# Normalising a kernel's retention heads in two parts inside the last attention chunk, and moving the last pair's first scores behind the second output block

## The chip, the cores and the metric

The kernel runs on the 8 cores of one Trainium2 chip, as one program per core. The metric is the device time in microseconds of the slowest core. A core has five engines that run at the same time and meet at semaphores: PE (TensorE, matmuls), DVE (VectorE), ACT (ScalarE), POOL (GpSimd) and SP (SyncE, which here issues every DMA).

## The reference, cut to what matters

One layer of a streaming encoder on 1024 prompt frames and 32 sample frames, model width 1024. Half of the mixer is retention (4 heads of width 128), half is attention over selected keys (8 heads of width 64, in 4 pairs):

```python
o_r, s_new = retention_chunkwise(q_r, k_r, v_r, s0, ret_block)
# retention_output: GroupNorm over each head, gain, swish gate
mu = jnp.mean(o, axis=-1, keepdims=True)
var = jnp.mean(jnp.square(o - mu), axis=-1, keepdims=True)
on = ((o - mu) * lax.rsqrt(var + NORM_EPS)).reshape(B, T, RET_WIDTH) * gn_gain
y_r = jax.nn.silu(g) * on
y_a = sparse_attend(q_a, k_all, v_all, q_i, ki_all, w_i, pos, topk)
mix = jnp.concatenate([y_r, y_a], axis=-1)
x = x + jnp.einsum('btm,md->btd', mix, w_out)
x = x + sq_relu_mlp(rms_norm(x, norm2), w_up, w_down)
y = rms_norm(x, norm_final)
```

The norm of a retention head needs that head's output alone. The output projection w_out needs all of `mix`, but a sum over its rows can be taken in any order.

## The kernel before, in words

Each core owns 128 prompt frames and 4 sample frames. It projects keys and values of all frames itself, in chunks of 256 columns of w_in ("A" 0 to 3 for the attention pairs, "R" 0 to 3 for the retention heads). A chunk is nine tiles of frames: 0 to 6 the other cores' prompt frames, 7 its own, 8 the sample frames. Products on split values (high and low part) go to three PSUM banks in turn; `TILE_USES` numbers these uses.

The order of all work is one list, `TL`, that `timeline()` writes; each engine walks it and takes the items that it has code for, so an item's place sets its place in every queue. `product(item)` appends an item and moves a clock by one; `later(k, item)` appends it once k more products have passed. SP walks the same list for its transfers.

In the last attention chunk, A 3, a tile `("A", 3, t)` passes through these steps. PE makes the product (L1292; for tile 8 a short pick of rows, L1306), ACT copies it out of PSUM into one of four slots `z_tiles` (L981), POOL rotates the keys (L805 to L807). `ahl` makes the high parts of keys and values on ACT and the low parts on DVE (L815, L816). `kt` turns the keys on PE (L1447) into a bank that ACT copies out. A slot is free for the next tile but three once its low parts are made. `("cache", 3, "v")` splits the cached values in two slots (ACT L981, DVE L1844).

The retention heads: `rf1` to `rf3` finish one head; the last of them reads it out of PSUM on DVE (L1900) with its mean and variance. `("rn", 0)` takes the square roots on ACT (L1182), for which ACT loads a table, and `("rn", 1)` normalises and gates all four heads on DVE (L1920, L1925). `("mix", 0)` turns the four heads on PE (L1313, 8 turns) once every tile has been copied out, DVE multiplies them by the gain into `x_mixed` (L1931), and ACT adds the three finished attention pairs (L981).

Then come eight output blocks `("part", b)`: PE multiplies seven of the eight row groups of `x_mixed` by w_out (L1570), DVE adds the block to x (L1938), for which x must have been loaded. The attention of the last pair runs between the blocks, in three steps: head 0 and head 1 over the prompt keys and the sample frames. Of each step `qk` is the scores (PE L1471, DVE L1833 the mask, ACT L1149 the exponential), `tr` turns them (PE L1313, ACT, DVE L1856), `pv` multiplies by the values (PE L1504, L1509), and after a step's last `pv` the row sums are turned (L1313) and ACT and DVE finish the head (L981, L1866 to L1870). A step's first `pv` waits for the head before it (`y_att`). At last `("O", j)` multiplies the eighth row group (L1579) when the last pair is done and all eight blocks are added, and the up (U) and down (D) projections follow (L1281).

## Time and profile before

| | |
|---|---|
| median of 3 runs | 573.83 us (571.81 to 608.53) |
| profiled execution | 573.21 us |
| span of its slowest core, 1 | 571.4 us |
| spans of the cores | 564.6 to 571.4 us |
| busy on core 1 | PE 507.0, DVE 247.3, ACT 215.3, POOL 215.5 us |
| chain that ended last | PE 70%, POOL 8%, ACT 7%, DVE 6% |

The span is the time from a core's first instruction to its last. The profiled execution's own time is 1.8 us longer than that of its slowest core. Instructions are named by line, engine and operation, written tensor first: `x_mixed<-psum,gn_cols`. A matmul of full float values shows two records, so an output block of seven has 14. PEld is the loading of weights into PE and overlaps with PE. Clock 1.00 is the full TensorE clock, 2.4 GHz, and 0.50 is 1.2 GHz.

### The profile page before, as it was taken

What the parts mean: (1) busy time and instruction counts of PE and PEld (TensorE: products, weight loads), DVE (VectorE), ACT (ScalarE), POOL (GpSimd) and SP (SyncE); (2) the same over time, 40 slices, a digit from 0 to 9 for tenths busy, and PEclk for the clock granted to TensorE, in tenths of its full rate; (3) what the DMA queues carried; (4) which work ended last, traced back from release to release, by engine and by line L of the source; (5) the groups of instructions that cost most, each with busy time, mean ns of one, the idle gap of its engine ahead of it and who ended that gap; (6) DMA issues with size and microseconds to landing.
All of it is one profiled execution on the core that took longest, in us unless ns stands there. A gap on an engine that the chain in (4) does not pass through costs nothing.

```text
span 571.4 us, 10336 instructions; the slowest of 8 cores (564.6 to 571.4 us)
## 1 busy us (share of the span) xinstructions
PE 507.0 (89%) x3982; PEld 461.3 (81%) x3982; DVE 247.3 (43%) x590; ACT 215.3 (38%) x492; POOL 215.5 (38%) x362
## 2 busy tenths in 40 slices
PE   3547989799999599899889999999699999999994
PEld 2344967699989399699669979999588999999994
DVE  2374576999999515334433343125445111000002
ACT  3527567344342425534573574325333110100002
POOL 0452162897886763757625553223200000000000
PEclk9866988979999889999998999999688999999998
DMA  8967302202020230221240130071397999985000
GB/s 239 315 184 250 117 1 76 75 2 75 0 88 2 73 111 2 75 79 47 87 149 1 42 95 2 3 237 48 99 311 285 267 335 372 296 281 200 1 1 38
DMA packets 17392, 70.87 MB, mean 124 GB/s; under 512 B 3856, under 2 KB 6808, under 8 KB 10688
## 3 DMA queue, kind: packets, MB, share of 16 engines
q1 hardware_dynamic: 17344, 70.22, 37.9%
q8 instruction: 32, 0.52, 0.4%
q14 instruction: 16, 0.13, 0.1%
HBM read 68.44 MB, written 1.76 MB: 123 GB/s over the span
## 4 chain that ended last, share of the span: by engine, by line
PE 70%; POOL 8%; ACT 7%; DVE 6%; issue 4%; DMA 4%; SPq 1%; ACTq 0%; POOLq 0%; DVEq 0%
PE psum L1292 30%; PE psum L1281 21%; POOL w_split L1236 3%; PE psum L1313 3%; DMA idx_score<-in_xT_other 3%; PE psum L1366 3%; PE psum L1570 2%; PE psum L1471 2%; PE psum L1504 2%; ACT w_split L981 1%; PE psum L1415 1%; PE psum L1447 1%; DVE x_split L1741 1%; DVE w_split L1747 1%; DMA x_in_more<-in_xT_other 1%
## 5 line engine op out<-in xcount | busy, mean ns | idle before, releaser
L1292 PE MATMUL psum<-w_split,x_split 128*128 128x256 f32 x1344 | 183.2, 294 | 0.2
L1292 PEld LDWEIGHTS psum<-w_split,x_split 128*128 128x128 f32 x1344 | 172.7, 196 | 1.9 <-ACT att_qT L981 0.7
L1236 POOL TENSOR_TENSOR w_split<-w_raw,w_split 128x256 fp32r<-128x256 f32 x76 | 59.8, 820 | 30.9 <-ACT w_split L981 30.5
L981 ACT ACTIVATE z_tiles<-psum,rms 128x256 f32<-128x256 f32 (+1 forms) x64 | 30.3, 474 | 107.9 <-PE psum L1292 95.2
L805 POOL TENSOR_TENSOR rope_tmp<-z_tiles,sin 128x128 f32<-128x128 f32 (+1 forms) x64 | 31.0, 485 | 97.4 <-ACT z_tiles L981 96.2
L1281 PE MATMUL psum<-h,w_late 128*128 128x132 f32 x512 | 62.3, 283 | 0.0
L1281 PEld LDWEIGHTS psum<-h,w_late 128*128 128x128 f32 x512 | 61.1, 192 | 0.0
L1292 PE MATMUL psum<-w_split,own_split 128*128 128x256 f32 x336 | 48.0, 302 | 12.2 <-POOL w_split L1236 6.9
L1281 PE MATMUL psum<-u,w_late 128*128 128x132 f32 x512 | 57.8, 276 | 0.0
L1281 PEld LDWEIGHTS psum<-u,w_late 128*128 128x128 f32 x512 | 57.7, 190 | 0.0
L1292 PEld LDWEIGHTS psum<-w_split,own_split 128*128 128x128 f32 x336 | 45.0, 205 | 13.6 <-issue 13.6
L1636 DVE TENSOR_SCALAR_CACHE_REDUCE mask_bias<-idx_score,select_state 128x1024 bf16<-128x1024 f32 (+1 forms) x35 | 43.6, 1250 | 1.2
L807 POOL TENSOR_TENSOR z_tiles<-z_tiles,rope_tmp 128x128 f32<-128x128 f32 (+1 forms) x64 | 32.3, 504 | 5.0
L806 POOL TENSOR_TENSOR z_tiles<-z_tiles,cos 128x128 f32<-128x128 f32 (+1 forms) x64 | 31.0, 484 | 5.0
L1716 DVE SCALAR_TENSOR_TENSOR u_relu<-psum,rstd_mid 128x264 f32<-128x264 f32 x16 | 6.9, 433 | 49.5 <-PE psum L1281 49.2
L1964 DVE TENSOR_TENSOR x<-psum,x 128x264 f32<-128x264 f32 x4 | 1.7, 433 | 55.9 <-PE psum L1281 55.9
L985 ACT ACTIVATE u<-u_relu 128x264 f32<-128x264 f32 x16 | 6.8, 425 | 49.8 <-DVE u_relu L1716 49.8
L981 ACT ACTIVATE w_split<-w_raw 128x2048 fp32r<-128x2048 f32 (+1 forms) x14 | 25.4, 1813 | 0.0
L815 DVE TENSOR_TENSOR att_k_split<-z_tiles,att_k_split 128x128 fp32r<-128x128 f32 (+1 forms) x27 | 10.1, 374 | 34.2 <-ACT att_v_split L981 34.0
L1207 ACT ACTIVATE x_sq<-psum 128x768 f32<-128x768 f32 (+3 forms) x4 | 2.4, 589 | 58.5 <-PE psum L1313 58.5
L1856 DVE TENSOR_TENSOR att_pT<-psum,att_pT 128x512 fp32r<-128x512 f32 (+2 forms) x24 | 11.9, 506 | 22.9 <-ACT att_pT L981 22.8
L1271 PEld LDWEIGHTS psum<-att_sample_qT,ident_r 128*128 128x128 f32 x109 | 21.7, 199 | 0.0
(230 smaller groups left out, 765.5 us busy)
## 6 DMA issues: line engine op xcount, KB each, us to landing
w_late<-in_w_chunks SPq DMA_DIRECT2D x36, 1024.0 KB, 9.8
w_raw<-in_w_chunks SPq DMA_DIRECT2D x15, 1024.0 KB, 5.8
x_in_more<-in_xT_other SPq DMA_DIRECT2D x5, 512.0 KB, 10.4
heads_out<-in_x_other SPq DMA_DIRECT2D x4, 512.0 KB, 7.0
x_rows<-in_x_other SPq DMA_DIRECT2D x3, 512.0 KB, 7.4
w_raw_more<-in_w_chunks SPq DMA_DIRECT2D x1, 1024.0 KB, 14.7
idx_score<-in_xT_other SPq DMA_DIRECT2D x2, 512.0 KB, 11.5
z_tiles<-in_cache_kT SPq DMA_DIRECT2D x4, 256.0 KB, 2.7
```

What stands on the lines that cost most here:

```text
L805: chain(eng.tensor_tensor(b, exchanged(v), s, ALU.mult))
L806: chain(eng.tensor_tensor(flat_d, flat_x, tab(c, r, 2 * heads, half), ALU.mult))
L807: return eng.tensor_tensor(dst, dst, tmp, ALU.add)
L981: return act.activation(out, in_, ACT.Copy, scale=scale)
L1236: ins = pool.tensor_tensor(lo, raw(c)[:, i, 0:w], hi.bitcast(F32), ALU.subtract)
L1271: pe.matmul(out, ident_r[:, 0:r], qsT[:, 0, 0, OWN_S:2 * OWN_S], start=False, stop=False)
L1281: ins = pe.matmul(banks[:, b, 0:OWN], w[:, k, b * P:(b + 1) * P], moving(k), start=first and k == 0, stop=last and k == KT - 1)
L1292: ins = pe.matmul(ps[0:r, bank, 0:w], tile_split(t, a, k), halves[:, b, k, 0:w], start=q == 0, stop=q == len(passes) - 1)
L1313: return pe.transpose(out, src, ident[0:r, 0:r])
L1366: ins = pe.matmul(ps[0:TAIL, n % 3, 0:OWN if own else w], split(c)[:, a, k, 0:TAIL], xq[:, k, b, :] if own else hl[:, b, k, first:first + ...
L1636: return dve.tensor_scalar(view(bias, k), view(score, k), one(thr, k).bitcast(F32), float(KMAX - TOPK[k]), op, ALU.add, accum_out=one(cnt, k))
L1856: ins = dve.tensor_tensor(pT[0:kr, 1, j:j + nt, 0:LINES[k]], src, pT[0:kr, 0, j:j + nt, 0:LINES[k]].bitcast(F32), ALU.subtract)
```

## The change

The four heads are put in two parts, `NORMED`: heads 0 to 2, and head 3. Square roots and scaling of part 0 come before head 3 has been finished; those of part 1 after tile 6. The turns become two items `("mix", 0)` and `("mix", 1)`, after tiles 6 and 8, which use the three PSUM banks in turn like products; the gain is applied by ACT as the scale of its copy out of PSUM, and DVE's multiply goes. Output blocks wait for the last of these copies. Adding a block to x is an item of its own, `("px", b)`, due 2.5 products after its block. The last pair gets its own places: its first scores come behind the second block, later steps come closer together, and the sample step's scores come earlier. The key turn of tiles 6 and 7 comes one product earlier.

```diff
+NORMED = (range(0, RET_HEADS - 1), range(RET_HEADS - 1, RET_HEADS))
...
-            later(ST_LAG if kind == "R" else KT_LAG, ("st" if kind == "R" else "kt", n, t))
+            later(ST_LAG if kind == "R" else KT_LAG - (n == 3 and t in (6, T_OWN)), ("st" if kind == "R" else "kt", n, t))
...
-        for n, (qk, tr, pv) in enumerate(((2, (4, 5), (5, 6)), (3, (6, 7), (7, 8)), (6, (8,), (9,)))):
+        steps = ((2, (4, 5), (5, 6)), (3, (6, 7), (7, 8)), (6, (8,), (9,)))
+        if p == PAIRS - 1:
+            steps = ((2, (4, 4.9), (5, 5.9)), (3, (5.8, 6.8), (6.9, 7.9)), (4.95, (7.5,), (7.95,)))
+        for n, (qk, tr, pv) in enumerate(steps):
...
-    later(6.2, ("rn", 0))
-    later(7.2, ("rn", 1))
+    for half, k in ((0, 4.2), (1, 7.2)):
+        later(k, ("rn", half, 0))
+        later(k + 1, ("rn", half, 1))
+        later(k + 3 - half, ("mix", half))
...
-    product(("mix", 0))
     for b in range(KT):
+        later(2.5, ("px", b))
         product(("part", b))
...
-TILE_USES = places("tail", "R", "A", "Q", "pt", "sm")
+TILE_USES = places("tail", "R", "A", "Q", "pt", "sm", "mix")
...
                 elif kind == "mix":
-                    act.wait_ge(mix_turned, 1)
-                    act.wait_ge(y_att, STEP[(PAIRS - 1, 0)])
-                    for k in range(2):
-                        ins = copy(xm[:, 4:7, QC[k]], pairs_out(k))
-                    ins.then_inc(mix_act, 1)
+                    act.wait_ge(mix_turned, item[1] + 1)
+                    act.wait_ge(gain_in, 16)
+                    for i, h in enumerate(NORMED[item[1]]):
+                        ins = copy(xm[:, h, :], ps[:, (TILE_USES[item] - 1) % 3, i * OWN:(i + 1) * OWN], gcol[:, h:h + 1])
+                    ins.then_inc(z_read, 1)
+                    if item[1] == 0:
+                        act.wait_ge(y_att, STEP[(PAIRS - 1, 0)])
+                        for k in range(2):
+                            ins = copy(xm[:, 4:7, QC[k]], pairs_out(k))
+                        ins.then_inc(mix_act, 1)
...
                 elif kind == "mix":
-                    pe.wait_ge(z_read, len(TILE_USES))
-                    pe.wait_ge(y_ret, 2)
-                    for f in range(4):
-                        turn(ps[:, 0, f * P:(f + 1) * P], y[:, 0, f * P:(f + 1) * P], P)
-                        ins = turn(ps[:, 2, f * OWN_S:(f + 1) * OWN_S], y[0:OWN_S, 1, f * P:(f + 1) * P], OWN_S)
+                    n = TILE_USES[item] - 1
+                    bank_ready(n)
+                    pe.wait_ge(y_ret, 2 * item[1] + 2)
+                    for i, f in enumerate(NORMED[item[1]]):
+                        turn(ps[:, n % 3, i * OWN:i * OWN + P], y[:, 0, f * P:(f + 1) * P], P)
+                        ins = turn(ps[:, n % 3, i * OWN + P:(i + 1) * OWN], y[0:OWN_S, 1, f * P:(f + 1) * P], OWN_S)
                     ins.then_inc(mix_turned, 1)
                 elif kind == "part":
...
                     pe.wait_ge(mix_act, 1)
-                    pe.wait_ge(mix_dve, 1)
+                    pe.wait_ge(z_read, len(TILE_USES))
...
-                elif kind == "mix":
-                    dve.wait_ge(gain_in, 16)
-                    dve.wait_ge(mix_turned, 1)
-                    for cols, src in ((slice(0, P), ps[:, 0, :]), (slice(P, OWN), ps[:, 2, 0:4 * OWN_S])):
-                        w = cols.stop - cols.start
-                        ins = dve.tensor_tensor(xm[:, 0:4, cols], src.rearrange("p (k c) -> p k c", k=4),
-                                                gcol[:, :].rearrange("p (k a) -> p k a", a=1).broadcast_to([P, 4, w]), ALU.mult)
-                    ins.then_inc(mix_dve, 1)
-                elif kind == "part":
+                elif kind == "px":
                     b = item[1]
-                    dve.wait_ge(product, PRODUCTS[item])
+                    dve.wait_ge(product, PRODUCTS[("part", b)])
                     dve.wait_ge(x1_in, 16)
                     dve.tensor_tensor(x1[:, b, :], ps[:, PART_BANKS[b % 4], 0:OWN], x1[:, b, :], ALU.add).then_inc(x1_part, 1)
```

The orders below name the instructions as they stand in a queue. First PE from tile 7's product to the first output block, before:

```order
L1292 MATMUL psum<-w_split,own_split 128x256 x13
L1271 MATMUL psum<-att_sample_qT,ident_r 128x4
L1292 MATMUL psum<-w_split,own_split 128x256 x11
L1447 MATMUL psum<-ident_r,att_k_split 128x128 x2
L1306 MATMUL psum<-small_groups,consts 32x256
L1447 MATMUL psum<-ident_r,att_k_split 128x128 x2
L1313 MATMUL psum<-consts,heads_out 128x128
L1313 MATMUL psum<-consts,heads_out 128x4
...
L1447 MATMUL psum<-ident_r,att_k_split 128x128 x2
L1570 MATMUL psum<-x_mixed,w_late 128x132 x7
```

and with the change, from the end of tile 6's product:

```order
L1308 MATMUL psum<-w_split,x_split 128x256 x11
L1329 MATMUL psum<-consts,heads_out 128x128
L1329 MATMUL psum<-consts,heads_out 128x4
...
L1463 MATMUL psum<-ident_r,att_k_split 128x128 x2
L1308 MATMUL psum<-w_split,own_split 128x256 x13
...
L1463 MATMUL psum<-ident_r,att_k_split 128x128 x2
L1322 MATMUL psum<-small_groups,consts 32x256
L1329 MATMUL psum<-consts,heads_out 128x128
L1329 MATMUL psum<-consts,heads_out 128x4
L1463 MATMUL psum<-ident_r,att_k_split 128x128 x4
L1587 MATMUL psum<-x_mixed,w_late 128x132 x7
```

Three heads' turns now stand ahead of tile 7's product and one head's behind tile 8's pick; two key turns stand ahead of the first block.

PE at the end of the last pair, from the seventh output block to the product of the last row group, before:

```order
L1570 MATMUL psum<-x_mixed,w_late 128x132 x7
L1504 MATMUL psum<-att_pT,att_v_split 128x256 x4
L1313 MATMUL psum<-consts,att_rden 64x128
L1313 MATMUL psum<-consts,att_probs 128x8 x4
L1313 MATMUL psum<-consts,att_probs 32x8
L1570 MATMUL psum<-x_mixed,w_late 128x132 x7
L1504 MATMUL psum<-att_pT,att_v_split 128x8 x5
L1509 MATMUL psum<-att_pT,att_v_split 128x8 x5
L1313 MATMUL psum<-consts,att_rden 64x8
L1579 MATMUL psum<-x_mixed,w_late 128x132 x8
```

and with the change, from the eighth block on:

```order
L1587 MATMUL psum<-x_mixed,w_late 128x132 x7
L1329 MATMUL psum<-consts,att_probs 128x8 x4
L1329 MATMUL psum<-consts,att_probs 32x8
L1520 MATMUL psum<-att_pT,att_v_split 128x256 x4
L1329 MATMUL psum<-consts,att_rden 64x128
L1520 MATMUL psum<-att_pT,att_v_split 128x8 x5
L1525 MATMUL psum<-att_pT,att_v_split 128x8 x5
L1329 MATMUL psum<-consts,att_rden 64x8
L1596 MATMUL psum<-x_mixed,w_late 128x132 x8
```

The last output block stood between the turns of the sample step and its value products (`128x8`); now the value products of head 1 and the turn of its row sums stand there.

DVE from head 3's finish on, with the change (before, all four heads stood in one piece behind `att_kT` and one more pair of low parts):

```order
L1901 TENSOR_TENSOR att_probs<-psum,consts 128x128
L1902 TENSOR_TENSOR att_probs<-psum,consts 32x4
L1908 SCALAR_TENSOR_TENSOR att_probs<-att_probs,psum 128x128
L1909 SCALAR_TENSOR_TENSOR att_probs<-ret_s,psum 128x128
L825 TENSOR_TENSOR att_k_split<-z_tiles,att_k_split 128x128
L826 TENSOR_TENSOR att_v_split<-z_tiles,att_v_split 128x2x64
L1938 TENSOR_SCALAR heads_out<-heads_out,ret_mv,ret_rs 128x128 x3
L1938 TENSOR_SCALAR heads_out<-heads_out,ret_mv,ret_rs 4x128 x3
L1944 TENSOR_TENSOR heads_out<-heads_out,gate 128x384
L1944 TENSOR_TENSOR heads_out<-heads_out,gate 4x384
L1917 COPY heads_out<-psum 128x128
```

Scaling and gate of three heads stand ahead of head 3's read-out (`COPY`).

## Rows read from the trace of the kernel before

**Rows 1.** Span and mean granted TensorE clock, from the list of all cores.

```profile
core 3: 564.6 us, clock 0.954
```

**Rows 2.** Chain that ended last, core 1, 394 to 409 us: start, length, engine and line.

```profile
397.70 2.86 DVE heads_out L1920 x8
...
400.59 1.28 DVE heads_out L1925 x2
...
402.33 0.38 PE psum L1447 x2
...
404.42 0.48 ACT z_tiles L981
...
404.94 2.48 PE psum L1313 x8
...
407.52 0.78 DVE x_mixed L1931 x2
```

**Rows 3.** Stretches, core 1: us, busy PE, PEld, DVE, ACT, POOL; clock, DMA share, GB/s.

```profile
401.00:405.00 4.00, 0.80 (x5) 0.28 (x3) 2.65 (x7) 1.73 (x6) 1.50 (x3) 0.91 0.00 0
405.00:418.00 13.00, 11.88 (x47) 9.94 (x47) 3.80 (x10) 4.76 (x12) 1.48 (x3) 0.50 0.65 193
418.00:434.00 16.00, 15.68 (x129) 14.35 (x128) 7.69 (x21) 5.60 (x13) 0.00 (x0) 1.00 0.98 325
434.00:438.00 4.00, 2.99 (x25) 2.83 (x24) 1.62 (x10) 0.18 (x1) 0.00 (x0) 1.00 0.86 354
438.00:442.00 4.00, 4.00 (x23) 4.00 (x23) 3.21 (x9) 2.04 (x5) 0.00 (x0) 0.57 0.35 121
```

**Rows 4.** Timeline of PE, core 1: start, length, line, what [idle before it].

```profile
408.44 3.42 PE L1570 MATMUL psum<-x_mixed,w_late 128*128 128x132 f32 x14 [0.60 <-DVE x_mixed L1931]
...
426.29 0.27 PE L1313 MATMUL psum<-consts,att_rden 128*64 128x128 f32 x1
...
437.49 0.38 PE L1579 MATMUL psum<-x_mixed,w_late 128*128 128x132 f32 x1 [1.01 <-DVE x_mixed L1870]
```

**Rows 5.** Timeline of ACT, core 1.

```profile
394.91 1.28 ACT L1182 ACT_TABLE_LOAD   x1
396.21 0.21 ACT L1182 ACTIVATE ret_rs<-ret_rs 128x4 f32<-128x4 f32 x1
...
402.37 0.48 ACT L981 ACTIVATE z_tiles<-psum,rms 128x256 f32<-128x256 f32 x1 [2.90 <-DVE att_v_split L816]
...
407.45 0.63 ACT L981 ACTIVATE x_mixed<-heads_out 128x384 f32<-128x384 f32 x2 [1.89 <-PE psum L1313]
```

**Rows 6.** Timeline of DVE, core 1.

```profile
391.08 0.29 DVE L1900 COPY heads_out<-psum 128x128 f32<-128x128 f32 x1 [2.80 <-PE psum L1550]
...
412.87 0.29 DVE L1938 TENSOR_TENSOR x<-psum,x 128x132 f32<-128x132 f32 x1 [3.62 <-DMA x<-in_xT_own]
...
427.78 0.28 DVE L1870 TENSOR_TENSOR x_mixed<-heads_out,psum 64x128 f32<-64x128 f32 x1
```

**Rows 7.** Chain that ended last, core 1, 417 to 440 us.

```profile
418.06 1.14 PE psum L1471 x4
...
424.24 1.58 PE psum L1570 x14
...
435.06 0.63 PE psum L1504 x5
```

**Rows 8.** Busy time by stretch after another short pause, core 1.

```profile
76.00:81.00 5.00, 2.86 (x14) 1.91 (x12) 3.29 (x8) 3.31 (x8) 4.84 (x8) 0.90 0.00 0
81.00:84.00 3.00, 3.00 (x10) 2.35 (x9) 2.70 (x4) 2.10 (x4) 0.18 (x1) 0.59 0.02 5
```

**Rows 9.** The same two stretches on core 3.

```profile
76.00:81.00 5.00, 3.46 (x24) 2.50 (x28) 4.91 (x9) 3.81 (x9) 2.61 (x5) 1.00 0.00 0
81.00:84.00 3.00, 3.00 (x33) 2.59 (x26) 2.29 (x4) 1.15 (x3) 0.00 (x0) 1.00 0.41 87
```

**Rows 10.** Busy time by stretch, core 3, after its pause at 397 us.

```profile
401.00:408.00 7.00, 6.09 (x26) 4.83 (x26) 2.33 (x7) 2.02 (x9) 1.41 (x3) 0.55 0.59 203
```

More of the change, by code:

```diff
@@ L695, in tr_unit_tiles, with head_cols @@
             return key_tiles(kind)[4 * u:4 * u + 4] if kind == 0 else key_tiles(kind)
+        def head_cols(half):
+            return slice(NORMED[half].start, NORMED[half].stop)
         def heads_in(i):
@@ L964, in _ @@
                 if item == ("O", 3):
-                    sp.wait_ge(y_ret, 2)
+                    sp.wait_ge(y_ret, 2 * len(NORMED))
                     sp.dma_start(gfin[:, :], io["norm_final"].partition_broadcast(P)).then_inc(late_in, 16)
@@ L1179, in _ @@
                     ins.then_inc(f_kw, 1)
[L1180 to L1189 removed]
+                elif kind == "rn" and item[2] == 0:
+                    part = head_cols(item[1])
+                    act.wait_ge(n_rec, item[1] + 1)
+                    act.activation(rs[:, 2, 0, part], rs[:, 1, 0, part], ACT.Sqrt)
+                    act.activation(rs[0:OWN_S, 2, 1, part], rs[0:OWN_S, 1, 1, part], ACT.Sqrt).then_inc(n_rstd, 1)
+                elif kind == "mix":
+                    act.wait_ge(mix_turned, item[1] + 1)
[8 more added lines that the diff above has]
+                        ins.then_inc(mix_act, 1)
                 elif kind == "O":
@@ L1906, in _ @@
                     dve.wait_ge(f_read, n + 1)
-                elif kind == "rn" and item[1] == 0:
+                elif kind == "rn" and item[2] == 0:
+                    heads = head_cols(item[1])
                     for k in range(2):
-                        ins = dve.tensor_scalar(rs[0:M[k], 0, k, :], mv[0:M[k], k, :, 1], EPS, None, ALU.add)
+                        ins = dve.tensor_scalar(rs[0:M[k], 0, k, heads], mv[0:M[k], k, heads, 1], EPS, None, ALU.add)
                     chain(ins)
                     for k in range(2):
-                        ins = dve.reciprocal(rs[0:M[k], 1, k, :], rs[0:M[k], 0, k, :])
+                        ins = dve.reciprocal(rs[0:M[k], 1, k, heads], rs[0:M[k], 0, k, heads])
                     ins.then_inc(n_rec, 1)
                 elif kind == "rn":
-                    dve.wait_ge(n_rstd, 1)
+                    dve.wait_ge(n_rstd, item[1] + 1)
                     for k in range(2):
                         m = M[k]
-                        for h in range(RET_HEADS):
+                        for h in NORMED[item[1]]:
                             part = y[0:m, k, h * P:(h + 1) * P]
@@ L1922, in _ @@
                     dve.wait_ge(silu_done, 1)
+                    heads = head_cols(item[1])
                     for k in range(2):
-                        part = y[0:M[k], k, 0:GROUP]
-                        dve.tensor_tensor(part, part, gate[0:M[k], k, :], ALU.mult).then_inc(y_ret, 1)
-                elif kind == "mix":
-                    dve.wait_ge(gain_in, 16)
-                    dve.wait_ge(mix_turned, 1)
-                    for cols, src in ((slice(0, P), ps[:, 0, :]), (slice(P, OWN), ps[:, 2, 0:4 * OWN_S])):
-                        w = cols.stop - cols.start
-                        ins = dve.tensor_tensor(xm[:, 0:4, cols], src.rearrange("p (k c) -> p k c", k=4),
-                                                gcol[:, :].rearrange("p (k a) -> p k a", a=1).broadcast_to([P, 4, w]), ALU.mult)
-                    ins.then_inc(mix_dve, 1)
-                elif kind == "part":
+                        part = y[0:M[k], k, heads.start * P:heads.stop * P]
+                        dve.tensor_tensor(part, part, gate[0:M[k], k, heads.start * P:heads.stop * P], ALU.mult).then_inc(y_ret, 1)
+                elif kind == "px":
                     b = item[1]
-                    dve.wait_ge(product, PRODUCTS[item])
+                    dve.wait_ge(product, PRODUCTS[("part", b)])
                     dve.wait_ge(x1_in, 16)
```

6 lines of the change are left out of this document (1 added, 5 removed).

## The prediction

> **What bounds the kernel now.** I read the views in the order core list, chain, stretches, timelines, and everything below is on core 1, one of the two slowest, except where core 3 is named. The chain shows a strand that is not TensorE's: from 397.70 us eight TENSOR_SCALARs (2.86 us) and two gate multiplies (1.28 us) hold VectorE; the low parts of three key tiles stand behind them; ScalarE's copy of the last tile out of PSUM at 404.42 us waits for one of these; the turns of the retention heads (404.94 us) wait for that copy; and the first output block waits for VectorE's multiply behind the turns [rows 2]. PE is busy for only 0.80 of the 4 us from 401 us. The granted clock then stays at 0.50, the 1.2 GHz level, until 418 us (a mean of 0.91 over 401 to 405 us puts its fall at about 404.3 us, so the half level lasts 13.7 us) [rows 3]. What this level costs: an output block of 14 matmul records takes 3.42 us [rows 4] against 1.58 us at the full level (2.4 GHz) [rows 7]. From 418 us PE is busy 15.68 of 16 us at clock 1.00: the kernel is bound by PE there. At the end of the pair come small matmuls and 1.01 us of idling before the last row of heads is multiplied (437.49 us) [rows 4], and the clock falls once more, to a mean of 0.57 over 438 to 442 us [rows 3]. Behind that PE is busy to the end and waits for no weight. So a microsecond gained ahead of 437.49 us is one at the end, save what the clock takes back.
>
> **The change, part by part.**
>
> *Normalising three heads early.* VectorE's six TENSOR_SCALARs are 3/4 of 2.86 us = 2.1 us, and the two multiplies 3/4 of 1.28 us, about 1.0 us. They now stand ahead of head 3's read-out, where VectorE idles 2.80 us [rows 6]; 3.1 us against 2.80 delays that read-out, and the low parts behind it, by up to 1.1 us, because the block must first wait for ScalarE's Sqrt. The copy that needs their slot stands just ahead of the table load of 394.91 us [rows 5], about 0.5 us after the delayed low parts, so this costs PE nothing; if it did, at most those 1.1 us.
>
> *The table load.* It moves with the Sqrt. In the trace the load begins at 394.91 us and the Sqrt starts at 396.21 us, 1.30 us later [rows 5]. ScalarE idles for longer than that around the new place, and only VectorE's first block is behind it. I take 0. The Trainium skill (ScalarE: Activation LUTs, What ACT_TABLE_LOAD costs) adds a drain of about 1.38 us to each switch; the trace shows none behind this load, and by the page the block on VectorE would end 1.4 us later, which would still leave the sum as it is.
>
> *The last head and the turns.* In place of 4.14 us in one piece, VectorE has head 3 alone, a quarter, about 1.0 us with the multiply. It stands behind the low parts of the cached values. Three heads' turns go between two products of PE, where nothing is waited for; one head's turn is left. ScalarE takes over VectorE's multiply by the gain: three copies, then the three finished pairs (0.63 us [rows 5]), then two Sqrts. My estimate for the three, from that row's two copies, is 0.8 us, so ScalarE gains 1.8 us of work between 398.4 and 400.2 us. Before, it stood idle for 2.90 us just then [rows 5], so most of this is covered, but the high parts of the next tile slide from 398.4 to 400.5 us.
>
> *When the first output block starts.* I walk it: high parts and cached values on ScalarE to 401.6; low parts, cached low part and head 3 on VectorE to 403.6; low part of tile 6 to 404.1; ScalarE's copy of the last tile to 404.5; head 3's scaled copy to 404.9. The block starts at about 404.95 us in place of 408.44 [rows 4]: 3.5 us earlier. Bounds: 407 us if ScalarE's added work is not covered (2 us later), 402.7 us if nothing but PE were in the way.
>
> *From there to the output of the last row of heads, at the full clock.* Rows give 17.0 us from 418.06 to 435.06 us, with two later score products, six blocks, all turns and all value products but the last [rows 7]. Ahead of it stand two more blocks (2 x 1.65), one score product (1.14) and two key turns (0.35 each, near the 0.38 of [rows 2]): 5.1 us. Together 22.1 us. The first scores standing behind the second block cost nothing: PE works on in either order, and the exponentials have two blocks to hide in.
>
> *What the new order adds.* The last sample value product waits until VectorE has finished the step before it. That takes from the end of the row-sum turn (426.56 us [rows 4]) to the end of the last multiply (428.06 us [rows 6]), 1.5 us. Before, a whole output block lay in between; now nothing does. +1.5 us. The product itself and its turn last 1.43 us and the chain behind them 1.0 us, as now. VectorE then adds two output blocks to x, moved behind these operations, and the next product needs both: 2 x 0.29 us [rows 6], partly overlapped, +0.5 us. The moved additions have a good side too: the first no longer sits before the mask, waiting for the transfer of x, which ended at 412.87 us [rows 6]; on a path that PE bounds this is worth 0.
>
> *Sum at the full clock.* 404.95 + 22.1 + 1.5 + 1.43 + 1.0 + 0.5 = 431.5 us against 437.49: 6.0 us less.
>
> *The clock.* It is the largest term, and the trace decides it only by likeness. In the 5 us from 400 us PE would be busy for some 3.6 us: product 1.8, key turns 0.9, small product 0.6, head turn 0.3. After another short pause core 1 was busy for 2.86 of 5 us and ran at a mean of 0.59 for the next 3 us [rows 8]; core 3 with 3.46 of 5 us stayed at 1.00 [rows 9]. So a fall is about even on one core, and near certain on one of the slow ones. Its length: 13.7 us at most [rows 3]; core 3 had a mean of 0.55 over 7 us after the same pause [rows 10], and its span is 564.6 us [rows 1]; the 3 us of [rows 8] are the shortest. I take 5 us, between the two shorter, because no idle gap follows in which PE could be found waiting (before, it idled 0.60 us ahead of the first block [rows 4]). 5 us at half speed cost 2.5 us; bounds 0 and 6.8. At the end of the pair the quiet stretch grows by the 2.0 us above; the fall there, 3.4 us long before (0.57 over 4 us), may become some 5.5 us: +1.0 us, bounds 0 and 3.
>
> *Total.* -6.0 + 2.5 + 1.0 = -2.5 us. The profiled execution took 573.21 us (span 571.4 us and 1.8 us around it), so 570.7 us; it stands 0.6 us under the median of 573.83 us, to which the forecast is carried over: 571.2 us.
>
> **The rivals.** Times are against 573.8 us.
> - *B, the clock holds* in the first stretch on the slow cores: -6.0 + 1.0, 568.8 us; without the longer second fall 567.8 us. For it: core 3 in [rows 9], and the pause is cut from 3.5 us with hardly any work to gaps of about 1 us. Against: eight cores must all be lucky. 0.20.
> - *C, the clock stays low* as long as before, which ends on the slower side. Place: the first blocks. Price: 6.8 us, with 1.0 us for the second fall, so +1.8 us, 575.6 us. It decides from a half-level stretch of about 10 us, since (6.0 - 1.0) x 2 = 10. For it: in the trace the eight turns and the first blocks ran at 0.50 with PE busy 11.88 of 13 us [rows 3], so work alone did not bring the clock back soon. A rule of the Trainium skill (TensorE: Matmul & The Clock Gate, PE-mode transpose) says the same of turns, which do not count as busy in the way that matmuls do; the trace, where 2.48 us of turns ran at the half level [rows 2, 3], agrees. By it the head turns and key turns in the pause would protect nothing. 0.15.
> - *D, ScalarE's queue ends last.* The copies of heads with a scale are put ahead of the high parts that VectorE waits for; with 2 us uncovered the first block starts at 407 us and the pause stays nearly as long: -2.5 + 2.0, 573.3 us. For it: each step from 400 to 404.9 us hands over between ScalarE and VectorE. Against: 2.90 us of idling there [rows 5]. 0.17.
> - *A, the forecast,* 0.48, its own range 569 to 573 us.
>
> **How the numbers follow.** The predicted time is A's, 571.2 us. The range reaches from B without a second fall to C: 567.5 to 575.5 us. A measurement of this kernel can tell about 2% (11.5 us) from no change. No case reaches that on either side: all that could be saved, the 6.0 us and the 1.7 us that the second fall costs now (4 us at 0.57), stays under it. I leave 0.03 for faster by over 2%, 0.95 for within 2%, 0.02 for slower by over 2%.
>
> **What would show it.** Right: the chain passes from ScalarE's scaled copy of one head to the first block near 405 us; VectorE's block of six lies before 393 us; PE idles about 1.5 us ahead of the last sample value product and 1.5 us ahead of the product of the last row of heads; that product starts between 432 and 435 us. Wrong: a first block later than 406.5 us (D), a half level of 10 us or more (C), none (B), or a start of PE's products before 397 us that has moved, which would mean that the early block does cost something.

## The result, and the profile after

The changed kernel took 568.86 us (median of 6 runs, 566.32 to 570.66) against 573.42 us of the kernel before (6 runs, 571.81 to 608.53): a ratio of 0.9924 with a 95% interval of 0.9895 to 0.9953, so 4.4 us less by the ratio. The forecast was 571.2 us in a range of 567.5 to 575.5. The profiled execution took 568.84 us; its slowest core is core 2, with a span of 567.1 us, and the rows below are from that core.

First the stretches (columns as in [rows 3]):

```profile
401.00:405.00 4.00, 2.77 (x20) 2.00 (x20) 2.39 (x8) 2.64 (x11) 2.45 (x5) 1.00 0.00 0
405.00:418.00 13.00, 11.66 (x91) 10.53 (x91) 4.82 (x13) 5.79 (x12) 0.96 (x2) 1.00 0.69 209
...
428.00:432.00 4.00, 1.61 (x12) 1.50 (x12) 1.75 (x9) 0.18 (x1) 0.00 (x0) 0.88 0.98 336
432.00:436.00 4.00, 4.00 (x18) 4.00 (x19) 2.60 (x8) 1.27 (x3) 0.00 (x0) 0.50 0.99 344
436.00:441.00 5.00, 5.00 (x39) 5.00 (x38) 0.75 (x2) 1.71 (x2) 0.00 (x0) 0.82 1.00 334
```

Beside [rows 3] two things stand out. Where PE was busy for 0.80 of 4 us and then ran at 0.50 for 13.7 us, it is now busy for 2.77 of 4 us, and the clock stays at 1.00 through all of 401 to 418 us. The second low stretch, at the end of the pair, has become longer: 0.50 over 432 to 436 us, 0.88 over the 4 us before and 0.82 over the 5 us behind, 6.8 us at the half level in all, where before there was a mean of 0.57 over 4 us, 3.4 us.

PE's timeline (start, length, line, what, [idle before it]; line 1329 holds all turns, 1587 the output blocks, 1520 the value products, 1596 the last row of heads, 1605 the sum of squares):

```profile
403.19 0.45 PE L1329 MATMUL psum<-consts,heads_out 128*128 128x128 f32 x2 [0.93 <-DVE heads_out L1944]
...
404.41 1.81 PE L1587 MATMUL psum<-x_mixed,w_late 128*128 128x132 f32 x14 [0.30 <-ACT x_mixed L991]
...
416.81 0.63 PE L1329 MATMUL psum<-consts,att_probs 128*128 128x128 f32 x4 [1.34 <-DVE att_pT L1873]
...
428.76 0.81 PE L1520 MATMUL psum<-att_pT,att_v_split 128*128 128x8 f32 x5 [1.82 <-DVE x_mixed L1887]
...
431.99 3.86 PE L1596 MATMUL psum<-x_mixed,w_late 128*128 128x132 f32 x16 [1.63 <-DVE x L1949]
...
440.54 1.63 PE L1605 MATMUL psum<-x_sq,ones 128*128 128x132 f32 x13
```

The first output block starts at 404.41 us and takes 1.81 us for 14 records, where it started at 408.44 and took 3.42 [rows 4]. Beside the 0.30 us ahead of the first block, four waits are left: 0.93 us ahead of the last head's turns, then 1.34, 1.82 and 1.63 us. The product of the last row of heads starts at 431.99 instead of 437.49 us [rows 4], 5.5 us earlier; the sum of squares starts at 440.54 us instead of 444.89.

VectorE's timeline:

```profile
388.27 1.61 DVE L1938 TENSOR_SCALAR heads_out<-heads_out,ret_mv,ret_rs 128x128 f32<-128x128 f32 x6
389.91 1.28 DVE L1944 TENSOR_TENSOR heads_out<-heads_out,gate 128x384 f32<-128x384 f32 x2
391.13 0.27 DVE L1917 COPY heads_out<-psum 128x128 f32<-128x128 f32 x1
...
402.30 0.74 DVE L1944 TENSOR_TENSOR heads_out<-heads_out,gate 128x128 f32<-128x128 f32 x2
...
412.74 0.29 DVE L1949 TENSOR_TENSOR x<-psum,x 128x132 f32<-128x132 f32 x1 [2.54 <-DMA x<-in_xT_own]
412.95 1.21 DVE L1850 CUSTOM_DVE_ANT_0 att_probs<-psum,mask_bias 128x1024 f32<-128x1024 f32 x1
...
431.34 0.50 DVE L1949 TENSOR_TENSOR x<-psum,x 128x132 f32<-128x132 f32 x2
```

The three heads cost 1.61 + 1.28 us and lie ahead of 391.13 us, where head 3's read-out stood at 391.08 before [rows 6]. The wait of the addition to x for its transfer is there too: 2.54 us, and the second mask stands right behind it.

ScalarE's timeline:

```profile
385.57 1.28 ACT L1193 ACT_TABLE_LOAD   x1
386.86 0.20 ACT L1193 ACTIVATE ret_rs<-ret_rs 128x3 f32<-128x3 f32 x1
...
398.29 0.90 ACT L991 ACTIVATE x_mixed<-psum,gn_cols 128x132 f32<-128x132 f32 x3 [0.61 <-PE psum L1329]
399.06 0.63 ACT L991 ACTIVATE x_mixed<-heads_out 128x384 f32<-128x384 f32 x2
...
403.92 0.35 ACT L991 ACTIVATE x_mixed<-psum,gn_cols 128x132 f32<-128x132 f32 x1
```

The table load (1.28 us) has moved ahead; the Sqrt follows 1.29 us after the load began. The copies with the gain take 0.90 us for three heads and 0.35 us for the last, and the output block at 404.41 us starts behind this last one.

The chain that ended last, 403 to 418 us:

```profile
407.03 5.62 DMA x<-in_xT_own
...
412.95 0.04 DVE att_probs L1850
...
415.97 0.70 DVE att_pT L1873
...
416.81 0.63 PE psum L1329 x4
```

It doesn't run through the first block. It follows the transfer of x (from 407.03 us on, 5.62 us), the mask behind the addition, the exponentials, and the split on VectorE that PE's turns wait for.

**One measure for all kernels.** The first output block starts between 399.4 and 404.4 us on the eight cores, so absolute times don't compare. Three stages do: from the start of tile 6's product to the first output block (the pause), from there to the product of the last row of heads (the pair), and from there to the sum of squares (the tail). Behind it come 126.5 us, whatever the kernel. In some executions of any kernel one die or both run for long stretches at a granted clock of 0.81 (the 126.5 us then become some 150.4 us), so ratios are taken over executions free of that, and a whole time marked "not comparable" below had too few of them. The table gives the least and the largest of the eight cores of each profile, in us, and in the last column on how many of the eight the clock fell to 0.50 in or right behind the pause.

| kernel | pause | pair | tail | clock fell |
|---|---|---|---|---|
| before | 14.0 to 14.2 | 26.3 to 29.1 | 7.4 | 8 |
| the change | 10.45 | 27.2 to 28.3 | 7.25 to 8.6 | 0 |
| e1 | 13.3 to 13.7 | 24.9 to 26.5 | 6.7 to 7.4 | 3 |
| e2 | 10.45 | 26.6 to 28.2 | 7.3 to 8.7 | 1 |
| e3, e8 | 10.45 | 25.4 | 6.65 to 7.4 | 0, 0 |
| e4 | 10.45 | 26.5 to 27.8 | 6.6 | 0 |
| e5, e11 | 13.3 to 14.2 | 27.3 to 29.7 | 7.25 to 7.6 | 8, 8 |
| e6, e10 | 10.6 to 11.0 | 26.5 to 30.3 | 7.25 to 8.5 | 5, 5 |
| e7, e9 | 10.45 | 25.0 | 6.6 | 0, 0 |
| e12 | 10.6 | 26.5 to 27.6 | 7.2 to 8.7 | 0 |

On the slowest core of each the sum was 14.10 + 29.05 + 7.40 = 50.55 us before and 10.46 + 27.58 + 8.55 = 46.59 us after: 3.96 us of the 4.4 us between the two spans; tile 6's product started 0.39 us earlier. So the pause gave 3.64 us and the pair 1.47 us, and the tail took 1.15 us back.

### The profile page after: what moved, and what is told of

Same layout as the page of the kernel before. It is cut to its first block, busy times and chain, and to the rows that moved or that the text cites. A ratio compares the mean times of both kernels' runs of the same rounds, so it can differ in the third digit from the quotient of the medians.

```text
span 567.1 us, 10348 instructions; the slowest of 8 cores (561.0 to 567.1 us)
## 1 busy us (share of the span) xinstructions
PE 498.4 (88%) x3982; PEld 454.4 (80%) x3982; DVE 246.4 (43%) x594; ACT 215.6 (38%) x498; POOL 218.7 (39%) x362
## 4 chain that ended last, share of the span: by engine, by line
PE 69%; POOL 9%; ACT 6%; DVE 5%; DMA 5%; issue 4%; SPq 1%; ACTq 0%; POOLq 0%; DVEq 0%
PE psum L1308 30%; PE psum L1297 21%; POOL w_split L1252 3%; PE psum L1329 3%; DMA idx_score<-in_xT_other 3%; PE psum L1382 2%; PE psum L1520 2%; PE psum L1487 2%; ACT w_split L991 1%; POOL z_tiles L817 1%; DVE x_split L1758 1%; PE psum L1463 1%; PE psum L1357 1%; POOL z_tiles L816 1%; DVE w_split L1764 1%
## 5 line engine op out<-in xcount | busy, mean ns | idle before, releaser
L817 POOL TENSOR_TENSOR z_tiles<-z_tiles,rope_tmp 128x128 f32<-128x128 f32 (+1 forms) x64 | 33.7, 527 | 5.0
L991 ACT ACTIVATE w_split<-w_raw 128x2048 fp32r<-128x2048 f32 (+1 forms) x14 | 25.4, 1811 | 0.0
L1873 DVE TENSOR_TENSOR att_pT<-psum,att_pT 128x512 fp32r<-128x512 f32 (+2 forms) x24 | 11.9, 509 | 26.4 <-ACT att_pT L991 26.3
```

The lines of the kernel that those rows point to most:

```text
L817: return eng.tensor_tensor(dst, dst, tmp, ALU.add)
L991: return act.activation(out, in_, ACT.Copy, scale=scale)
L1873: ins = dve.tensor_tensor(pT[0:kr, 1, j:j + nt, 0:LINES[k]], src, pT[0:kr, 0, j:j + nt, 0:LINES[k]].bitcast(F32), ALU.subtract)
```

## The experiments

The theory after the result: the change consists of two parts with opposite signs. Normalising in two parts shortens the pause and keeps the clock up; the new places of the last pair's steps take part of that back. The rivals: the new places help as well; or the clock held for another reason than the moved turns.

**e1: the kernel before, with its pause filled.** A helper issues 128x512 products whose results are not used, 4 ahead of a key turn and 9 ahead of the turns of the heads.

```
+    if item == ("kt", 3, 5):
+        fill(9, 4)
...
 elif kind == "mix":
+    fill(9, 9)
```

> The kernel before, with PE's pause between tile 8's pick and the turns of the heads filled: 4 and then 9 extra matmuls of 128x512 (about 0.22 us each at the full clock) into the scores' bank, whose result nothing reads. No wait is removed and the pause ends when it ended. Theory 1 (most of what the change gained is the clock that no longer falls there): the granted clock stays at 1.00 from 401 to 437 us, PE's work of 404.9 to 418 us runs at the full level, the product of the last row of heads starts about 6 us earlier, near 431.5 us; ratio to before 0.988 to 0.992. Theory 2 (the gain is VectorE's and ScalarE's shorter path, the clock is incidental): the same start within 1 us, ratio 0.998 to 1.002. If the clock still falls, the filler is not what it looks at and the run says nothing of the price.

The whole time, 598.21 us, is not comparable. Core 1 in two stretches, and the end of its pause with the first block:

```profile
405.00:418.00 13.00, 13.00 (x91) 11.94 (x91) 8.58 (x25) 7.10 (x20) 4.30 (x10) 0.89 0.08 22
436.00:440.00 4.00, 4.00 (x39) 3.99 (x38) 2.29 (x7) 1.44 (x3) 0.00 (x0) 1.00 0.98 334
```

```profile
416.04 2.33 PE L1320 MATMUL psum<-att_qT,ident_r 128*128 128x512 f32 x9
418.21 1.66 PE L1313 MATMUL psum<-consts,heads_out 128*128 128x128 f32 x8
...
420.89 1.81 PE L1580 MATMUL psum<-x_mixed,w_late 128*128 128x132 f32 x14 [0.73 <-DVE x_mixed L1941]
```

With the pause filled, PE is busy for 13.00 of 13 us (the mean clock of 0.89 comes from the 7.4 us ahead of the filled part). Behind it the clock is full, a block takes 1.81 us, and the pair takes 24.85 us on this core, 4.2 us less than the 29.05 of before. The eight turns in the pause take 1.66 us (418.21) in place of 2.48. On four other cores the clock held too, but the pair took 25.3 to 26.5 us: there PE waited up to 1.55 us ahead of a score product, behind the addition to x. On three cores the clock still fell, for 3.4 us. So the low clock alone was worth about 4 us of the pair before, on the one core where nothing else took its place, and down to 2.5 us where the transfer of x did. The pause itself was 0.7 to 0.8 us shorter on cores 6 and 7. In all that is less than the 6 us expected.

**e2: the change, with x transferred earlier.** On SyncE's queue the transfer of x stands ahead of the outputs of the last key tiles instead of behind them.

```
+                if item == ("A", 3, T_OWN):
+                    sp.wait_ge(product, last_use(CHUNK_NO[("A", 3)]))
+                    sp.dma_start(x1[:, :, :].rearrange("p k c -> p (k c)"), io["xT_own"]).then_inc(x1_in, 16)
...
-                if item == ("x1",):
-                    sp.wait_ge(product, last_use(CHUNK_NO[("A", 3)]))
-                    sp.dma_start(x1[:, :, :].rearrange("p k c -> p (k c)"), io["xT_own"]).then_inc(x1_in, 16)
```

> The changed kernel, with one DMA moved on SP: x is fetched ahead of the four transfers of tile 7's and 8's keys and values, as soon as the last product of chunk A 3 is done (near 402 us in place of 407.0). Theory 1 (the first added block waits for x until 412.7 us and holds the second mask behind it on DVE, which ends as a 1.3 us stall of PE ahead of a turn): x is there before 409 us, DVE's wait of 2.5 us and PE's of 1.3 us go, the time falls by about 1.3 us, ratio to before 0.989 to 0.991 where the change alone has 0.992. Rival (mask, exponential and turn are late by themselves): the stall stays above 0.7 us and the time is that of the change.

VectorE and PE on core 2:

```profile
405.77 0.29 DVE L1949 TENSOR_TENSOR x<-psum,x 128x132 f32<-128x132 f32 x1
407.56 1.23 DVE L1850 CUSTOM_DVE_ANT_0 att_probs<-psum,mask_bias 128x1024 f32<-128x1024 f32 x1 [1.50 <-PE psum L1487]
```

```profile
411.43 0.63 PE L1329 MATMUL psum<-consts,att_probs 128*128 128x128 f32 x4 [0.31 <-DVE att_pT L1873]
...
423.38 0.96 PE L1520 MATMUL psum<-att_pT,att_v_split 128*128 128x8 f32 x5 [1.82 <-DVE x_mixed L1887]
...
427.30 3.66 PE L1596 MATMUL psum<-x_mixed,w_late 128*128 128x132 f32 x16 [1.63 <-DVE x L1949]
```

The addition no longer waits, and PE's wait ahead of the turns is 0.31 us in place of 1.34, here and on all cores. In the change it is 0.89 to 1.81 us on four cores and 0.31 on the other four. The waits of 1.82 and 1.63 us stay. But the clock now falls during the last sample value product (on core 2 23.7 us behind the start of the first block, against 26.6 in the change), and pair and tail together take 34.6 to 36.9 us, against 34.5 to 36.7 in the change. So the late x costs PE up to 1.5 us, and yet no gain of moving it alone is shown. The whole time, 603.33 us, is not comparable.

**e3 and e8: the change, with the last pair's steps at their old places.**

```
-    steps = ((2, (4, 4.9), (5, 5.9)), (3, (5.8, 6.8), (6.9, 7.9)), (4.95, (7.5,), (7.95,)))
+    steps = ((1, (3, 4), (4, 5)), (2, (5, 6), (6, 7)), (5, (7,), (8,)))
```

> The changed kernel with the second part of the change undone: the last pair's items get the places of the kernel before (scores behind the first output block, one output block between the sample step's turns and its value products); heads in two parts, key turns and late additions stay. Theory 1 (the new places cost at the end of the pair, the wait for the head before and a longer fall of the clock): the 1.8 us of PE idling ahead of the sample value product go, the second fall is 3.4 to 5 us long in place of 8 to 10, PE idles some 0.5 us ahead of the first scores; 2 to 3.5 us faster than the change, ratio to before 0.986 to 0.989. Rival (the new places are what keeps PE fed): PE idles 1 us or more between the first blocks, ratio 0.993 to 0.997.

> The kernel of the third run once more, timed in more rounds, because its interval there left open whether it beats the change: the changed kernel with the second part undone. Theory 1 (the new places cost 2 us up to the product of the last row of heads and about 1 us of clock behind it): ratio to before 0.985 to 0.989, below the change's 0.9924. Rival (what the stages gain is lost elsewhere): 0.991 to 0.994.

e3 took 569.04 us, ratio 0.9832 (0.9715 to 0.9948), which decides nothing; e8 took 565.62 us, ratio 0.9866 (0.9846 to 0.9885), which lies wholly below the interval of the change. It is a ratio of four executions to four of the kernel before, so the stages weigh more. In both the pair took 25.4 us on all sixteen cores. PE on core 0 of e8:

```profile
424.80 1.84 PE L1587 MATMUL psum<-x_mixed,w_late 128*128 128x132 f32 x14
426.49 0.78 PE L1520 MATMUL psum<-att_pT,att_v_split 128*128 128x8 f32 x5
...
429.69 3.00 PE L1596 MATMUL psum<-x_mixed,w_late 128*128 128x132 f32 x16 [1.63 <-DVE x L1949]
```

The last sample value product (426.49) follows an output block without a wait, where the change waited 1.82 us. The wait of 1.63 us stays: it belongs to the late additions to x. The clock falls for some 3.4 us as before, on two cores of each not at all. So the second part of the change costs 1.7 to 2.9 us in the pair, and the tail takes 7.25 to 8.6 us in place of 6.65 to 7.4; without it the kernel is faster than with it.

**e4: the change, with the two waits at the end of the pair filled** by 7 products each, ahead of the last sample value product and ahead of the last row of heads.

> The changed kernel with 7 extra matmuls of 128x512 on PE in each of the two gaps at the end of the pair (ahead of the sample value products and ahead of the product of the last row of heads); nothing reads their result. Theory 1 (the second fall is brought on by these gaps and costs half its length): the clock stays at 1.00 from 425 to 445 us, and the time falls by about 3.5 us less what the filler overshoots, ratio to before 0.985 to 0.988. Rival (the small value products or the thin products behind bring the clock down whatever the gaps hold): the fall stays, 0.992 to 0.994.

```profile
424.14 1.87 PE L1336 MATMUL psum<-att_qT,ident_r 128*128 128x512 f32 x7
426.21 0.81 PE L1529 MATMUL psum<-att_pT,att_v_split 128*128 128x8 f32 x5 [0.20 <-DVE x_mixed L1898]
...
427.74 1.90 PE L1336 MATMUL psum<-att_qT,ident_r 128*128 128x512 f32 x7
429.47 2.00 PE L1607 MATMUL psum<-x_mixed,w_late 128*128 128x132 f32 x16
```

```profile
428.00:441.00 13.00, 12.85 (x102) 11.85 (x101) 6.04 (x18) 3.73 (x8) 0.00 (x0) 1.00 0.99 340
```

The clock stayed at 1.00 on all eight cores from the pause to the end of the tail, and the tail took 6.6 us on all. The pair took 26.55 us where x was there in time (0.31 us ahead of the turns) and up to 27.8 where it wasn't (1.14 to 1.52 us). So the new places take 26.55 + 6.63 us at the full clock. On core 2 of the change, the late x adds 1.03 us to the first, and the second fall 1.9 us to the second. The second fall of the kernel before, 3.4 us long, added only 0.8 us (7.4 against 6.6 us). The whole time was 579.19 us, 567.39 at the lowest, and is not comparable, so the ratio expected is not tested.

**e5 and e11: the kernel before, with the new places alone.**

```
+    if p == PAIRS - 1:
+        steps = ((3, (5, 5.9), (6, 6.9)), (4, (6.8, 7.8), (7.9, 8.9)), (5.95, (8.5,), (8.95,)))
```

> The kernel before with only the new places of the last pair's items (first scores behind the second output block, no block left between the sample step's turns and its value products); heads normalised in one piece, additions to x where they were. Theory 1 (the places cost by themselves): from the first output block to the product of the last row of heads 30.5 to 31.5 us in place of 29.0, the second fall of the clock 2 to 4 us longer, ratio to before 1.003 to 1.007. Rival (they gain, or are neutral): 29.0 us or less, ratio 0.997 to 1.001.

> The kernel of e5 once more: the heads normalised in one piece as before, only the last pair's steps at the change's places. Theory 'new places cost': where the clock falls as before, the wait ahead of the last sample value product (1.8 us) and the late product of the last row of heads make the stage 0.7 to 1 us longer than the 29.0 us of the kernel before, ratio 1.001 to 1.003. Rival 'the new places shorten the half level': the stage is 27.4 us, ratio 0.997. At e5 both were seen, 27.35 us on three cores and 29.7 us on five.

e5 took 597.95 us, ratio 1.0421, and is not comparable. e11 took 574.07 us against 572.26, ratio 1.0024 (1.0009 to 1.0040): slower by 1.4 us (0.5 to 2.3), as the first theory had it. The pair took 29.7 us on six cores and 27.3 on the two whose half level was short, where the kernel before had 29.05 and 26.3. PE on core 7, the slowest:

```profile
409.08 3.42 PE L1573 MATMUL psum<-x_mixed,w_late 128*128 128x132 f32 x14 [0.60 <-DVE x_mixed L1934]
...
435.19 1.25 PE L1507 MATMUL psum<-att_pT,att_v_split 128*128 128x8 f32 x5 [1.82 <-DVE x_mixed L1873]
```

The wait of 1.82 us is there without the first part of the change. The rival, that the new places help as well, falls.

**e6 and e10: the change, with three heads' turns left in the pause.** They are normalised early, but turned beside the last head's.

```
-    later(k + 3 - half, ("mix", half))
+    later(9.1 + half / 10, ("mix", half))
```

> The changed kernel with the turns and scaled copies of heads 0 to 2 put back behind tile 8, just ahead of head 3's; the heads are still normalised in two parts at the new places. Theory 1 (what shortens the pause is VectorE's block broken up; the moved turns only fill): the first output block starts within 0.5 us of the change's start, counted from tile 6's product, because ScalarE is freed by as much before as it is loaded behind, and the clock still holds in the first stretch; ratio to before 0.990 to 0.994. Rival (the turns had to move too): the first block starts 1.5 to 2 us later and the clock falls there on some cores; ratio 0.996 to 1.000.

> The kernel of e6 once more: three heads are normalised early, but their turns stay in the pause. If the moved turns are what kept the clock up, the half level returns behind the pause on most cores, and the stage from the first output block to the last row of heads takes 28 to 30 us there against 27.2 to 28.3 us of the change; the whole lies 2 to 3 us above the change, at 571 to 572 us (ratio 0.996 to 0.999). If the clock was luck, the stage lies at 27.5 us as in the change.

e6 took 596.04 us, ratio 1.04, and is not comparable. e10 took 569.06 us, ratio 0.9941 (0.9928 to 0.9954), above the change's by 0.0017, with intervals that overlap; 0.996 to 0.999 was expected. Its profile on core 4, stretches and PE:

```profile
403.30:409.50 6.20, 6.20 (x30) 6.20 (x31) 0.97 (x4) 2.81 (x8) 0.00 (x0) 0.52 0.46 145
```

```profile
399.65 1.72 PE L1329 MATMUL psum<-consts,heads_out 128*128 128x128 f32 x8
401.29 0.54 PE L1463 MATMUL psum<-ident_r,att_k_split 128*128 128x128 f32 x4
403.27 3.42 PE L1587 MATMUL psum<-x_mixed,w_late 128*128 128x132 f32 x14 [1.44 <-ACT x_mixed L991]
```

The pause is as short as in the change but for 0.15 us (10.60 against 10.45), and PE idles about as much in it (1.44 against 1.23 us). But the idling lies in one piece, and the clock fell on 5 of 8 cores (in e6 on 5 too), for 3 to 7 us each: on core 4 a mean of 0.52 over 6.2 us, and a block of 3.42 us. So moving the turns didn't buy time in the pause; it bought the clock. That is seen in the stages (a pair of 28.0 to 30.3 us where the clock fell, of 26.5 us where it held). On core 4 the last sample value product starts 26.2 us behind the first block, against 23.3 us on core 7, where the clock held: 2.9 us for this fall, and the rest of the pair's 3.7 us belongs to the second fall, which begins well ahead of the last row of heads there. In the whole time none of it is clear of the noise.

**e12: the order of e10, with six more turns where PE idled.**

```
+def fill_turns(masks, times):
+    ...
+    for _ in range(times):
+        turn(ps[:, S0, 0:P], ident[:, :], P)
...
 elif kind == "part":
+    if b == 0:
+        fill_turns(9, 6)
```

> The order of e10 (three heads' turns stay in the pause), with six more turns of 128 columns put ahead of the first output block, where PE idled 1.44 us; their result is not used. In e10 these 1.44 us followed 2.3 us of turns, and the clock fell on 5 of 8 cores, while in the change, with the turns elsewhere and a longest gap of 0.93 us, it fell on none. Theory 'idling in one piece': turns are work like any other, so with the gap filled the clock stays at 1.00 on all cores, the stage takes 26.5 to 27.3 us, and the ratio is that of the change, about 0.992. Rival 'turns protect nothing': the stretch without a product is still 3.6 us long, filled or not, so the half level comes on most cores again, the stage takes 28 to 30 us there, and the ratio is 0.994 to 0.995. The start of the first block, 10.6 us behind tile 6's product, should not move in either case.

```profile
404.50:418.00 13.50, 13.19 (x103) 11.92 (x104) 5.68 (x15) 6.51 (x15) 0.00 (x0) 1.00 0.77 238
```

```profile
400.86 1.72 PE L1329 MATMUL psum<-consts,heads_out 128*128 128x128 f32 x8
402.51 0.54 PE L1470 MATMUL psum<-ident_r,att_k_split 128*128 128x128 f32 x4
402.89 0.84 PE L1329 MATMUL psum<-consts 128*128 128x128 f32 x6
404.49 1.81 PE L1596 MATMUL psum<-x_mixed,w_late 128*128 128x132 f32 x14 [0.77 <-ACT x_mixed L991]
```

From 400.86 us to the block there is still no product, only turns: 3.6 us as in e10, but with 0.77 us of idling. The clock stayed at 1.00 behind the pause on all eight cores. The pair took 26.5 to 27.6 us. The rival "turns protect nothing" falls. The run does not tell idling in one piece from idling in all: the filled pause has less of both (0.77 us), and no run had as much idling as e10 in shorter pieces. The whole time, 595.52 us, is not comparable.

**e7 and e9: the best of these together.** Old places, x transferred early, 5 products ahead of the last row of heads, and the additions to x not delayed at the end:

```
-    later(2.5, ("px", b))
+    later(min(2.5, 7.95 - b), ("px", b))
...
 elif kind == "O":
+    if j == 0:
+        fill(12, 5)
```

> Heads in two parts with the old places of the last pair (the kernel of the third run), and three things more: x fetched ahead of the transfers of tile 7's and 8's keys and values, the last two output blocks added to x ahead of the last head's chain, and 5 extra matmuls of 128x512 on PE ahead of the product of the last row of heads. Theory 1: 0.5 us from the additions and 0.7 us from a clock that holds there (6.6 us from that product to the sum of squares in place of 7.4), x early worth nothing on this order; 1.2 us faster than the third run's kernel, ratio to before 0.982 to 0.986. Rival (the additions and the fall cost nothing by themselves): the time of that kernel.

> The kernel of e7 once more, on another chip or at another hour, because its times there went from 563.7 to 587.8 us. Its stages are fixed by its order: from the first output block to the product of the last row of heads 25.0 us, from there to the sum of squares 6.6 us, no fall of the clock, on every core. Against 25.4 and 7.4 us of e8 that is 1.2 us, so a time of 564 to 565 us, and a ratio near 0.985. If the order of instructions alone decides the clock, both figures come back unchanged; if the clock held by luck, some cores show 7.4 us or a half level again.

```profile
427.64 1.43 PE L1336 MATMUL psum<-att_qT,ident_r 128*128 128x512 f32 x5
428.91 1.96 PE L1605 MATMUL psum<-x_mixed,w_late 128*128 128x132 f32 x16
```

The fillers (427.64) end where the last row of heads begins, no wait is left, and pair and tail take 25.0 and 6.6 us on all sixteen cores: the clock is a matter of the order here, not of luck. e7 took 575.29 us, ratio 0.9858 (0.9797 to 0.9918); e9 571.30 us, ratio 0.9889 (0.9872 to 0.9907) where 0.985 was expected, its three lowest executions 564.03 to 566.57 us. By stages it is 1.2 us ahead of e8 (10.45 + 25.0 + 6.6 = 42.0 against 10.45 + 25.4 + 7.4 = 43.2 us), but the two ratios don't show it: e8's is lower. Both have a point estimate below the change's; only e8's interval is clear of it.

## Why the prediction was right, and where it missed

- *The early block:* forecast 2.1 + 1.0 us at no cost. Measured 1.61 + 1.28 us, the first put too long and the second too short; head 3's read-out stands at 391.13 against 391.08 us, and counted back from tile 6's product 0.44 us later, within the 1.1 us allowed. Right.
- *Table load:* forecast 0; the Sqrt began 1.29 us after the load, 1.30 before [rows 5]. Right.
- *First block:* forecast 404.95, measured 404.41 us; 0.39 of the 0.54 us is an earlier start of tile 6's product. The pause became 3.64 us shorter, 3.5 forecast, and e10 shows that the early block does this without the moved turns (10.6 us). Rival D (ScalarE's queue ends last) is out.
- *From the block to the last row of heads at the full clock:* forecast 22.1 + 1.5 + 1.43 + 1.0 + 0.5 = 26.5 us; four cores of e4 and three of e10 measured 26.5 to 26.6. The terms were less exact than their sum. On core 2 the block to the end of the last row-sum turn took 22.53 us, or 21.5 without the 1.03 us of x (22.1 forecast), the wait 1.82 (1.5), and 428.76 to 431.99 us makes 3.23 (2.93).
- *First fall of the clock:* forecast 5 us, +2.5; measured none. This term was mis-sized by all of its 2.5 us; "none" was the sign named for rival B, and B, held at 0.20, described what happened. The step that failed is the likeness of [rows 8, 9]. From two cores of another pause, one with a fall and one without, the prediction took even odds for a core and near certainty for one of the slow ones; with this pause the clock fell on 1 of 56 cores. How finely this depends on the order, e10 shows: with 1.44 us of idling in one piece in place of 0.93 and 0.30 us, it fell on 10 of 16. The price of a long fall was too high as well. C's 6.8 us takes half of 13.7 us, but 4.1 us of these lay in the pause, ahead of the first block at 408.44 us; e1 measured up to 4.2 us in the pair and up to 0.8 us in the pause.
- *Transfer of x:* priced at 0 "on a path that PE bounds". On core 2 it cost 1.03 us (a wait of 1.34 in place of the 0.31 us of e2). The prediction saw the first addition leave its place ahead of the mask and didn't ask which mask it would meet next: the second mask had moved behind it, and with the clock up that mask came sooner than the transfer, which landed at 412.65 us, almost when it did before (412.87 [rows 6]).
- *The exchange of scores and second block:* forecast to cost nothing, and nothing speaks against it. At the full clock the new places take 26.55 us against 25.4 of e3 and e8, 1.1 us more. Of that 1.82 us are the wait at the end (forecast as +1.5); some 0.8 us of short waits that the old places have (0.52 and 0.28 us on core 0 of e8) go. The late additions, +0.5, have their price in the 0.4 us between the pairs of e8 and e9, though e9 changes the transfer of x and fills the wait too.
- *Second fall:* forecast +1.0 us; the tail of core 2 took 8.55 against 7.40 us, +1.15. The size is right for this core and partly by luck. The fall is 6.8 us long, 5.5 forecast, and starts in the wait of 1.63 us, where it costs little. On the other cores of the change it is 3.4 to 10.2 us long, and the tail lies between 7.25 and 8.6 us. And the 1.7 us put on the 3.4 us of before were 0.8 us by e4.

In sum: 404.95 instead of 404.41 (-0.54), first fall (-2.5), x (+1.03), second fall (+0.15) make -1.86 us beside the forecast -2.5, so -4.36; the sum of squares came 4.35 us earlier (440.54 instead of 444.89 us). Of the signs named, PE's release by ScalarE's scaled copy (404.41), the block of six before 393 us and the two waits came; the chain doesn't pass the first block, as it goes by the transfer of x, and the last row of heads starts at 431.99, just ahead of the 432 to 435 us named. The time lies inside the range and 2.3 us under the point. The range was 8 us wide, nearly twice the change itself, so lying inside it says little of the mechanism; the path through the pause and the sum at the full clock say more. Rival B's 568.8 us is met for B's reason, the clock that held, but partly by luck: by the sum above the change is worth 4.4 us and not B's 5.0, as B knew nothing of the transfer of x, and the median of the kernel before had moved from 573.83 to 573.42 us.

## What to carry to other kernels

A pause can be paid twice: once in itself and once in the clock behind it. Here the pause became 3.6 us shorter, and the low clock behind it had cost up to 4.2 us more (e1). Even between two orders with the same pause it decided up to 2.9 us per core (e10). So when something must wait, try small work between two short waits rather than in front of a long one, or fill the wait; that the splitting itself helps, and not the 0.2 us less of idling, is not shown. Judge a change of two parts part by part: the one that moved work out of the pause earned all of the gain, and the one that moved steps later gave 2 to 4 us of it back by stages, some 3 us by e8's ratio. A step moved behind a block needs a look at what stands behind it on every other queue, transfers included.

## What the runs showed of the hardware

- Turns keep the clock up here. With 3.6 us of nothing but turns ahead of the first block, the clock fell on 5 of 8 cores when PE idled 1.44 us of it in one piece (e10), and on none of 8 when six more turns filled 0.84 us (e12). The Trainium skill (TensorE: Matmul & The Clock Gate, PE-mode transpose) says that a transpose does not count as PE being busy in the way a matmul does. The measurement speaks against it for the f32 turns of this kernel, and the measurement decides.
- Whether the clock falls is not quite fixed by the order. Over the seven profiles with the change's pause (the change, e2, e3, e4, e7, e8, e9) it held on 55 of 56 cores; with the order of e10 and e6 it fell on 10 of 16. With the fillers of e7 and e9 it held on all 16 cores to the end of the tail.
- The half level had different lengths behind the same pause: in e11 it lasted 6.8 us on two cores, where the pair took 27.3 us, and 10.2 us on six, with 29.7 us. What sets it was not tried.
- A low stretch cost less than half its length here: 13.7 us cost up to 4.2 us in the pair and up to 0.8 us ahead of it (e1), 6.8 us cost 2.9 us (e10), and 3.4 us at the end cost 0.8 us (before against e4).
